# The first gate chunk of the second feed-forward network on tokens that are not yet normalised

## The edit

Chunk `gu0` alone takes `hah` and `hal`, the high and low parts of h g(1 + scale) without 1/rms and without shift. Its products begin between the two halves of the sums of squares. The tokens' side is widened from 68 to 98 columns (`WIDE`): columns 68 to 97 repeat the shifts of prompt and sample, so rows 96 and 97 of the product hold shift times weights. ScalarE copies these two rows to `shift_w`, and one product of two rows (rms by token, `root_row`) with them adds the shift, times rms, to the chunk. Silu and the multiplication by the values then take 1/rms by token (`inv_col`) as a factor. The normalised tokens `u2h` and `u2l` are made two units later in the plan, for `gu1` and the chunks behind it; h_turn of `gu0` comes one unit later.

The diff's core:

```diff
     put(CH["out1b"][5], ("norm2",))
+    put(CH["out0a"][5], ("shifts",))
+    put(CH["gu0"][4] + 1, ("u2",))
     for n in range(KF // 2):
-        put(CH[f"gu{n}"][5] + 2, ("h_turn", n))
+        late = f"gu{n}" in UNSCALED
+        if late:
+            put(CH[f"gu{n}"][5] + 1, ("add_shift", n))
+        put(CH[f"gu{n}"][5] + (3 if late else 2), ("h_turn", n))
...
+                if name in UNSCALED:
+                    e.activation(shift_w[SHIFT_AT:WIDE, int(name[2:]), :], PS[SHIFT_AT:WIDE, bank, :], ACT.Copy
+                                 ).then_inc(gate_kept, 1)
+                elif name == "gn":
...
                     e.activation(sqn[:, ks, :], h[:, ks, OWN0:T], ACT.Square).then_inc(n_sq, 1)
-                e.wait_ge(n_ms, n + 1)
+                    if n == 0:
+                        e.wait_ge(u2_made, x + 1)
+                        e.activation(hah[:, ks, 0:NO], un[:, ks, :], ACT.Copy).then_inc(u2_hi, 1)
+                if n == 0:
+                    for v in SPLIT_AT[CH["gu0"][4]]:
+                        late_split(v)
+                e.wait_ge(n_ms, 2 * n + 1)
                 e.activation(rin[:, :], rin[:, :], ACT.Sqrt).then_inc(n_root, 1)
...
+                elif kind == "shifts":
+                    e.activation(hah[:, :, NO:WIDE].rearrange("p k (r c) -> p k r c", c=NMOD),
+                                 mods[:, 48:56, :].unsqueeze(2).broadcast_to([P, KD, (WIDE - NO) // NMOD, NMOD]),
+                                 ACT.Copy).then_inc(u2_hi, 1)
+                elif kind == "add_shift":
+                    i = entry[1]
+                    bank = CHUNKS.index(CH[f"gu{i}"]) % 2
+                    e.wait_ge(filled[bank], 1)
+                    e.activation(stok[:, i, :], PS[0:NO, bank, 0:256], ACT.Silu, scale=inv_col).then_inc(gate_kept, 1)
...
                 elif kind == "norm2":
                     squares(0)
+                elif kind == "u2":
                     for x, (a, b) in enumerate(U2_PARTS):
-                        e.wait_ge(u2_made, x + 1)
+                        e.wait_ge(u2_made, 2 + x + 1)
                         e.activation(u2h[:, a:b, :], un[:, a:b, :], ACT.Copy).then_inc(u2_hi, 1)
...
                     if entry[1] == "out":
-                        chain(by_condition(un[:, 4 * n:4 * n + 4, :], own, 56 + 4 * n, 4, ALU.mult))
+                        by_condition(un[:, 4 * n:4 * n + 4, :], own, 56 + 4 * n, 4, ALU.mult).then_inc(u2_made, 1)
...
+                elif kind == "shifts":
+                    e.wait_ge(u2_hi, 1)
+                    e.tensor_tensor(hal[:, :, NO:WIDE].rearrange("p k (r c) -> p k r c", c=NMOD),
+                                    mods[:, 48:56, :].unsqueeze(2).broadcast_to([P, KD, (WIDE - NO) // NMOD, NMOD]),
+                                    f(hah[:, :, NO:WIDE]).rearrange("p k (r c) -> p k r c", c=NMOD), ALU.subtract
+                                    ).then_inc(u2_lo, 1)
                 elif kind == "norm2":
+                    for x in range(2):
+                        ks = slice(4 * x, 4 * x + 4)
+                        e.wait_ge(u2_hi, 1 + x + 1)
+                        e.tensor_tensor(hal[:, ks, 0:NO], un[:, ks, :], f(hah[:, ks, 0:NO]), ALU.subtract
+                                        ).then_inc(u2_lo, 1)
                     for v in SPLIT_AT[CH["out1b"][5]]:
                         late_lo(v)
                     e.wait_ge(filled[bank], use + 1)
+                    mean_square()
+                    for v in SPLIT_AT[CH["gu0"][4]]:
+                        late_lo(v)
+                    e.wait_ge(n_root, 1)
+                    for c, a, b in ((0, 0, TO), (1, TO, NO)):
+                        at_ = SHIFT_AT + c
+                        ins = e.tensor_scalar(root_row[:, a:b], rin[SHIFT_AT:WIDE, a:b], ident[SHIFT_AT:WIDE, at_:at_ + 1],
+                                              None, ALU.mult)
+                    ins.then_inc(n_ms, 1)
+                    e.wait_ge(n_ms, 2)
                     inv_rms(0)
+                    chain(e.tensor_tensor(diag_inv, rin[0:NO, :], ident[0:NO, 0:NO], ALU.mult))
+                    e.tensor_reduce(inv_col, diag_inv, AX.X, ALU.add).then_inc(emptied[bank], 1)
+                    e.wait_ge(*took(entry))
+                elif kind == "add_shift":
+                    i = entry[1]
+                    bank = CHUNKS.index(CH[f"gu{i}"]) % 2
+                    e.wait_ge(gate_kept, 2 * i + 2)
+                    e.scalar_tensor_tensor(out=htok[:, i, :], in0=PS[0:NO, bank, 256:512], scalar=inv_col,
+                                           in1=stok[:, i, :], op0=ALU.mult, op1=ALU.mult).then_inc(emptied[bank], 1)
+                elif kind == "u2":
...
-                    scaled(*U2_PARTS[0]).then_inc(emptied[bank], 1)
-                    e.wait_ge(*took(entry))
+                    chain(scaled(*U2_PARTS[0]))
                     shifted(*U2_PARTS[0])
...
-                    elif name[0:2] == "gu":
-                        e.wait_ge(u2_lo, 1)
+                    elif name == "gu1":
...
+            def own_sums(bank, x):
+                e.wait_ge(n_sq, x + 1)
+                for k in range(4 * x, 4 * x + 4):
+                    ins = mm(PS[:, bank, 0:NO], ones[:, :], sqn[:, k, :], start=(k == 0), stop=(k == KD - 1),
+                             skip_group_check=True)
+                return ins
+
+            def first_gate(sum_bank):
+
+                v = CH["gu0"][4]
+                bank, use = USE["unit", v]
+                o = PS[0:WIDE, bank, :]
+                hi, lo = (lambda k, x=x: split_place(x, v + k // KPU).rearrange("p (k m) -> p k m", k=KPU)[:, k % KPU, :]
+                          for x in range(2))
+                own_sums(sum_bank, 0)
+                e.wait_ge(emptied[bank], use)
+                e.wait_ge(u2_hi, 2)
+                for k in range(4):
+                    if k % KPU == 0:
+                        e.wait_ge(l_lo, v + k // KPU + 1)
+                    mm(o, hah[:, k, :], hi(k), start=(k == 0), stop=False, skip_group_check=True)
+                    mm(o, hah[:, k, :], lo(k), start=False, stop=False, skip_group_check=True)
+                own_sums(sum_bank, 1).then_inc(filled[sum_bank], 1)
+                e.wait_ge(u2_hi, 3)
+                for k in range(4, KD):
+                    if k % KPU == 0:
+                        e.wait_ge(l_hi, v + k // KPU + 1)
+                    mm(o, hah[:, k, :], hi(k), start=False, stop=False, skip_group_check=True)
+                e.wait_ge(u2_lo, 3)
+                for k in range(KD):
+                    mm(o, hal[:, k, :], hi(k), start=False, stop=False, skip_group_check=True)
+                for k in range(4, KD):
+                    if k % KPU == 0:
+                        e.wait_ge(l_lo, v + k // KPU + 1)
+                    ins = mm(o, hah[:, k, :], lo(k), start=False, stop=(k == KD - 1), skip_group_check=True)
+                ins.then_inc(l_used, 4)
...
+                    first_gate(bank)
+                elif kind == "add_shift":
+                    i = entry[1]
+                    bank = CHUNKS.index(CH[f"gu{i}"]) % 2
+                    e.wait_ge(gate_kept, 2 * i + 1)
+                    e.wait_ge(n_ms, 2)
+                    mm(PS[0:NO, bank, :], root_row, shift_w[SHIFT_AT:WIDE, i, :], start=False, stop=True,
+                       skip_group_check=True).then_inc(filled[bank], 1)
```

More of the change, by code:

```diff
@@ L147 @@
 U2_PARTS = ((0, 2), (2, KD))
+UNSCALED = ("gu0",)
+SHIFT_AT = 96
+WIDE = SHIFT_AT + NMOD
 OPENS = {20: range(10, 13), 62: range(13, 17), 68: range(17, 19)}
@@ L412, in build @@
         ml = place(o_end, "ml", [P, KD, NO], F32R)
+        shift_w = at("shift_w", o_end[0], [P, 2, 512])
         xtok = place(o_end, "xtok", [NO, 2, 512])
@@ L418, in build @@
         assert o_end[0] <= u_end
+        root_row = sqn[SHIFT_AT:WIDE, 0, :]
+        diag_inv, inv_col = sqn[0:NO, 1, :], sqn[0:NO, 2, 0:1]
         o_set = [0]
@@ L430, in build @@
         assert o_set[0] <= 3 * SET
+        hah = at("hah", SET + 2 * 4 * P * 4, [P, KD, WIDE], F32R)
+        hal = at("hal", SET + 2 * 4 * P * 4 + KD * WIDE * 4, [P, KD, WIDE], F32R)
+        assert 2 * KF * NO * 4 <= SET + 2 * 4 * P * 4 and 2 * KD * WIDE <= 2 * 1024
         h2h = at("h2h", 0, [P, KF, NO], F32R)
@@ L656, in build @@
             sem("x_added"), sem("n_sq"), sem("n_ms"), sem("n_root"), sem("u2_made"), sem("u2_hi"), sem("u2_lo"))
-        h_silu, h2_hi, n_sum = sem("h_silu"), sem("h2_hi"), sem("n_sum")
+        gate_kept, h2_hi, n_sum = sem("gate_kept"), sem("h2_hi"), sem("n_sum")
         y_ready, y_sent, stored = sem("y_ready"), sem("y_sent"), sem("stored")
@@ L1106, in evacuate @@
                 e.wait_ge(l_used, c[5] + 1)
-                if name == "gn":
+                if name in UNSCALED:
+                    e.activation(shift_w[SHIFT_AT:WIDE, int(name[2:]), :], PS[SHIFT_AT:WIDE, bank, :], ACT.Copy
+                                 ).then_inc(gate_kept, 1)
+                elif name == "gn":
```

(38 more changed lines are left out.)

## The program it belongs to

```python
def rms_norm(x, g):
    xf = x.astype(jnp.float32)
    y = xf * lax.rsqrt(jnp.mean(xf * xf, axis=-1, keepdims=True) + EPS)
    return (y * g.astype(jnp.float32)).astype(x.dtype)

def modulate(x, g, shift, scale):
    return rms_norm(x, g) * (1 + scale[:, None, :]) + shift[:, None, :]

def swiglu(u, w_gu, w_down):
    gate, val = jnp.split(u @ w_gu, 2, axis=-1)
    return (jax.nn.silu(gate) * val) @ w_down

# decoder_layer, behind the token mixer (D_MODEL 1024, D_FF 2816):
    h = h + mod[:, 1, 2][:, None] * mix
    h = h + 0.5 * mod[:, 2, 2][:, None] * swiglu(modulate(h, gn[2], mod[:, 2, 0], mod[:, 2, 1]),
                                                 lw['w_ffn2_gu'], lw['w_ffn2_down'])
    return h, state
```

## Baseline

| what | value |
|---|---|
| time, median of 3 runs | 713.8 us (711.14 to 730.53) |
| time of the profiled execution | 714.3 us |
| its span, slowest core (core 1) | 712.5 us (others from 702.9) |
| mean granted TensorE clock, core 1 | 0.976 |
| TensorE (PE) busy | 667.2 us, 94% |
| VectorE (DVE) busy | 541.3 us, 76% |
| ScalarE (ACT) busy | 360.2 us, 51% |
| HBM over the span | 205 GB/s |
| share of TensorE in the chain that ended last | 85% |

### One profiled run, no edit

The page is one execution under the profiler, slowest core; times in us unless marked ns, Lnnn a source line. Parts: engine busy times, 40 slices in busy tenths (PEclk is TensorE's granted clock), DMA queues, the critical chain, the costliest instruction groups (busy, mean ns, idle before and its releaser), DMA issues.

```text
span 712.5 us, 12115 instructions; the slowest of 8 cores (702.9 to 712.5 us)
## 1 busy us (share of the span) xinstructions
PE 667.2 (94%) x4731; PEld 550.9 (77%) x4731; DVE 541.3 (76%) x872; ACT 360.2 (51%) x594; POOL 93.0 (13%) x106
## 2 busy tenths in 40 slices
PE   3749999999999999999999998999899999899996
PEld 0329988888899999999999997988446665566654
DVE  2356987776788999858688887545998679799985
ACT  2047555444456666711212117233677866687772
POOL 4234000000000000003112223633050000000000
PEclk9969999999999999999999998999999999799999
DMA  8973268787514322376767518348976479999970
GB/s 243 297 265 109 89 220 289 238 263 242 207 61 148 120 83 100 111 244 225 240 208 230 154 64 275 102 119 198 321 220 211 145 237 320 338 332 323 339 263 17
DMA packets 39073, 146.27 MB, mean 205 GB/s; under 512 B 5343, under 2 KB 5983, under 8 KB 35416
## 3 DMA queue, kind: packets, MB, share of 16 engines
q1 hardware_dynamic: 36592, 140.07, 60.1%
q0 software_dynamic: 1904, 4.89, 2.7%
q10 hardware_dynamic: 520, 0.53, 0.3%
HBM read 144.93 MB, written 1.07 MB: 205 GB/s over the span
## 4 chain that ended last, share of the span: by engine, by line
PE 85%; DMA 6%; DVE 4%; issue 2%; ACT 2%; POOL 0%; SPq 0%; DVEq 0%; ACTq 0%
PE PS L1994 29%; PE PS L1945 20%; PE PS L2231 6%; PE PS L2232 6%; PE PS L2233 6%; PE PS L2087 5%; DMA ada<-in_w_ada 4%; PE PS L1894 3%; PE PS L1961 2%; PE PS L2121 1%; DMA w<-in_w 1%; DVE raw_lo L1312 1%; DMA raw<-in_w_late 1%; PE PS L2337 1%; PE PS L2321 1%
## 5 line engine op out<-in xcount | busy, mean ns | idle before, releaser
L1994 PE MATMUL PS<-X,wh 128*128 128x258 f32 x1120 | 204.5, 284 | 0.0
L1994 PEld LDWEIGHTS PS<-X,wh 128*128 128x128 f32 x1120 | 173.2, 189 | 12.7 <-issue 7.5
L1994 PE MATMUL PS<-X,wl 128*128 128x258 f32 x560 | 158.2, 283 | 0.0
L1994 PEld LDWEIGHTS PS<-X,wl 128*128 128x128 f32 x560 | 105.7, 189 | 0.0
L902 ACT ACTIVATE wh<-raw 128x640 fp32r<-128x640 f32 (+2 forms) x34 | 27.8, 816 | 109.7 <-PE PS L1945 91.0
L1945 PE MATMUL PS<-hl,wh 128*128 128x258 f32 x352 | 71.1, 283 | 0.0
L1378 DVE TENSOR_TENSOR wl<-S,wh 128x512 fp32r<-128x512 f32 x80 | 55.1, 688 | 15.7 <-ACT wh L967 15.1
L967 ACT ACTIVATE wh<-S 128x512 fp32r<-128x512 f32 x80 | 50.5, 631 | 29.1 <-DVE S L1396 16.6
L1945 PEld LDWEIGHTS PS<-hl,wh 128*128 128x128 f32 x352 | 54.6, 190 | 0.0
L1294 DVE TENSOR_TENSOR wl<-raw,wh 128x768 fp32r<-128x768 f32 (+2 forms) x35 | 32.8, 939 | 27.5 <-ACT wh L902 27.4
L1945 PE MATMUL PS<-X,wh 128*128 128x258 f32 x272 | 52.6, 284 | 0.0
(11 more groups left out here) (557 smaller groups left out, 1487.5 us busy)
## 6 DMA issues: line engine op xcount, KB each, us to landing
ada<-in_w_ada SPq DMA_DIRECT2D x24, 1024.0 KB, 6.8
raw<-in_w_gu SPq DMA_DIRECT2D x44, 512.0 KB, 4.9
raw_l<-in_w_late SPq DMA_DIRECT2D x32, 512.0 KB, 7.8
raw<-in_w_late SPq DMA_DIRECT2D x31, 512.0 KB, 8.1
ada_l<-in_w_ada SPq DMA_DIRECT2D x24, 512.0 KB, 5.0
raw_e<-in_w_late SPq DMA_DIRECT2D x16, 512.0 KB, 9.7
raw_h<-in_w_late SPq DMA_DIRECT2D x14, 512.0 KB, 7.9
raw_b<-in_w_late SPq DMA_DIRECT2D x14, 512.0 KB, 11.1
```

The lines of the kernel that those rows point to most:

```text
L1994: ins = mm(triple(i, PASS_BANK[j]), w[:, k, :], X[:, s, which, k, :], start=(j in (A11, A12, S1) and k == 0 and w is wh_ and which == 0), ...
```

## Expected

No load is late: TensorE waits for the second norm's chain, then runs at half clock. Second chunk ending near 620 us instead of 622 gains 1 to 3 us, less up to 0.7 us for the extra product: 711.9 us, range 707.5 to 716.5.

## On the chip

New time over old: 1.0036, so close to no change.

The changed kernel is slightly slower, by less than 2% but clear of the noise: 717.49 us median (712.11 to 785.3) beside 714.35 us (711.14 to 730.53) for the kernel before, 42 runs each. The ratio is 1.0036, with a 95% interval of 1.0020 to 1.0053, so about 2.6 us (714.35 x 0.0036); it is taken from the runs in the chip's faster state, the medians from all runs. The profiled execution took 717.47 us.

The account below looks back on a forecast made before the run.

Parts of the forecast that it names:

- Most that can come back, 5.7 us: Before and in the first gate chunk: 2.83 us idle plus 2.9 us over a full-clock chunk, at most 5.7 us.
- First chunk ends near 608.5 us: First gate chunk: started about 5 us earlier, between the halves of the sums, it would end near 608.5 us.
- Second chunk starts at about 611 us: Second gate chunk: needing the normalised tokens, it starts at about 611 us, leaving TensorE a new gap of 2 to 3 us.
- Another 2 us or so behind the first unit: Behind the second chunk's first unit: shift product waits about 2 us for ScalarE's copy, behind roundings and two 1.04 us splits.
- Second chunk ends near 620 us instead of 622: End of the second gate chunk: near 620 us instead of 622, a gain of 1 to 3 us.
- The way to the other side: Second chunk: two new gaps keep the clock at 0.50, products take 0.43 us instead of 0.23; kernel ends near 717 us.

## Review

### Why the prediction was wrong

The main cause of the slowdown is that the change does not take the norm's chain off TensorE's path. It moves the wait behind the first chunk (the first hole, 2.03 us) and adds a second one behind the second chunk's first unit, for the shift product; and the half clock, which the kernel before had too, now lies more fully on dense products. The mean tail, from the output projection's last product to ScalarE's last copy of the down projection, grew from 103.19 to 105.38 us. With TensorE kept busy in its holes by filler products whose results nobody reads, so that the clock held 1.00 in both kernels, it was 101.10 us for the old order and 102.45 us for the new one. So of the 2.2 us of growth, 1.35 us are work and waits, and 0.84 us are the clock's larger share (2.93 us in the changed kernel, 2.09 us in the old one). Of the 1.35 us, 0.87 us are the late place of the shift product: with it in the first hole, and the holes filled, the tail was 101.58 us. The last 0.48 us were not isolated; in the trace TensorE then waits for the weight splits, which ScalarE and VectorE make only after the tokens' second rounding.

Point by point:

- **Most that can come back, 5.7 us (2.83 us of idleness and 2.9 us of half clock).** As an upper bound it held. Filling the holes of the old order, without any reordering, gave back 2.8 us on the slowest core, near the 2.9 us of the sum, but only 2.1 us in the mean of the cores. (The next chunk's 5.67 us is 5.68 us in the trace, 622.29 less 616.61; the sum does not change.)
- **First chunk ends near 608.5 us.** It ended near 609.7 us, on a core that was 0.17 us late. Its products began at 603.09 us and the second half of the sums stands between them for about 0.8 us.
- **Second chunk starts at about 611 us.** It started at 611.77 us. The hole of 2 to 3 us was there, 2.03 us. The Sqrt's table load, which I had put into the chain, ended at 606.39 us, 0.1 us behind the mean, and cost next to nothing; by the trace, VectorE's two weight splits inside the chain cost about 2 us and the change's own small VectorE steps 0.9 us; no run takes them out. A table load took 1.28 us each time. The Trainium skill ("ScalarE: Activation LUTs", What ACT_TABLE_LOAD costs) gives about 1283 ns for the load itself, and the trace agrees. The Trainium skill adds there a drain of about 1380 ns to each switch, and in that the trace differs: the load starts 0.02 us behind ScalarE's split before it, and the Sqrt 0.01 us behind the load.
- **Another 2 us or so behind the first unit, for ScalarE's copy and two splits.** On the core without half clock there it was 2.02 us of waiting and a 1.07 us product, where I had put up to 0.7 us for the product. This term was too small: the 0.7 us is the mean of one record in a group of plain fp32 products of the same 512 columns, and such a product shows as two records (192 for the 96 products of that loop, two for the shift product).
- **Second chunk ends near 620 us instead of 622.** This is the step that failed: the second chunk was priced at the full clock. The granted clock fell to 0.50 at 612.3 us and stayed there for about 10 us, so the shift product took 1.97 us, twelve products of the next two units took 0.43 us each instead of 0.23, and the chunk ended near 624 us. With the holes filled and every wait left in place, it ended 20.2 us behind the output projection's last product, which on the old kernel's core would be 620.5 us. So the waits were priced about rightly, and the clock was missed. That run also shows how little was left to win with the clock: 0.9994 of the old kernel's time (0.9974 to 1.0014), against the gain of about 2 us in the forecast of 711.9 us.
- **The way to the other side.** I had named exactly this, the two holes keeping the clock at 0.50 through the second chunk and an end near 717 us, and had then left it outside the range, which ended at 716.5 us. The kernel before gave the reason to take it for the likely one: there the holes around the sums, of 0.78, 0.43 and 2.83 us on the slowest core, came with a fall of the clock on every one of the eight cores. On three of them, the slowest among them, it fell during the second half of the sums, ahead of the long hole. The change leaves TensorE two holes, which the prediction itself put at 2 to 3 us and at about 2 us.
- **The cores.** I read the old kernel from its slowest core, whose half-clock stretch lasted 10.2 us. On five of the eight it lasted only 6.8 us, so the old kernel was better than that core showed, by up to 1.5 us of tail, and there was less to win.

The Trainium skill ("TensorE: Matmul & The Clock Gate", Part 1, "Wait — 56ns, not 53.3ns?") gives start-to-start times of 426.7 ns for a 512-column product at 1.2 GHz and 215.7 ns at 2.4 GHz. The traces agree at the lower level (0.43 us) and show 0.23 us at the upper.

### What to carry to other kernels

Starting the consumer early on unfinished data helps only if the rest of the chain ends before that early work does; count what the extra copies, products and roundings do to the queues of the engines that finish the chain. When a reordering leaves holes of TensorE, price what follows it at half clock as well, on all cores and not only the slowest, and ask where the half clock lay before. A short run of filler products in the old order separates clock from waits; here that alone took as much off the tail (2.1 us) as the reordering added to it.

### What the runs showed of the hardware

The granted clock differed between cores at the same work. With the shift product early, three cores fell to 0.50 at the start of the second chunk and five did not, although their holes were the same (0.68 and 0.28 us ahead of it on cores 1 and 6). In the kernel before, short holes came ahead of a fall: on cores 1, 4 and 6 it fell behind holes of 0.78 and 0.43 us at most, so that the second half of the sums took 1.70 to 1.98 us instead of 1.11 us; on the other five it fell inside the hole of 2.89 us behind the sums. The stretches at 0.50 lasted about 3.4, 6.8 or 10.2 us in the three kernels that had any in this stage (before: 6.8 or 10.2; changed: 3.4 or 10.2; shift product early: 6.8), and TensorE's work did not always end them: from 616 to 622 us on core 2 of the changed kernel it was busy 6.00 of 6.00 us and stayed at 0.50. And with 11 to 17 filler products of 476 or 490 columns in TensorE's holes, whose results nobody reads, the clock stayed at 1.00 in this stage on all eight cores of three kernels.
